# Expert weights laid out in 8 KB runs, and some idle matmuls issued in column groups

**Profiler page.** How to read it: one execution, slowest core, us unless ns; L and a number is a source line. 1 busy time by engine, 2 the same in 40 slices (tenths; PEclk the granted TensorE clock), 3 DMA queues, 4 the chain that set the end, 5 groups by cost and what they waited for, 6 DMA issues and landing times.

```text
span 1177.1 us, 12988 instructions
## 1 busy us (share of the span) xinstructions
PE 1046.6 (89%) x4612; PEld 555.6 (47%) x4613; DVE 517.1 (44%) x554; ACT 262.8 (22%) x375; POOL 352.8 (30%) x315
## 2 busy tenths in 40 slices
PE   7884595984999988999999999999999999699993
PEld 5672374752688743333333333333333333378772
DVE  2499999999455561010101001010101011999862
ACT  2422333234211100101101010101111012454551
POOL 3293949665000001222222121222222222412333
PEclk8996797987999979999999999999999999889997
DMA  8110100030800697999999999999999972723200
GB/s 249 36 36 1 53 1 1 0 143 0 339 36 36 223 391 267 392 391 394 396 396 394 397 393 389 386 395 389 396 392 388 381 288 95 309 81 117 76 36 36
DMA packets 116815, 268.35 MB, mean 228 GB/s; under 512 B 8072, under 2 KB 21416, under 8 KB 115760
## 3 DMA queue, kind: packets, MB, share of 16 engines
q1 hardware_dynamic: 108720, 250.63, 57.1%
q0 software_dynamic: 8064, 17.30, 4.1%
HBM read 255.57 MB, written 20.71 MB: 235 GB/s over the span
## 4 chain that ended last, share of the span: by engine, by line
PE 63%; DVE 28%; DMA 3%; issue 2%; ACT 2%; POOL 0%; POOLq 0%; SPq 0%; DVEq 0%; ACTq 0%
PE ps L1559 27%; PE ps L1578 14%; DVE acc L1099 14%; PE ps L392 5%; PE ps L393 5%; PE ps L394 5%; PE ps L1547 2%; PE ps L1568 1%; DVE xh L1335 1%; DVE yt L1337 1%; PE ps L1498 1%; DMA xh<-in_x_dram 1%; DMA hblk<-h_dram,gidx 1%; DVE wgl L1295 1%; DVE st L1340 1%
## 5 line engine op out<-in xcount | busy, mean ns | idle before, releaser
L1559 PE MATMUL ps<-gu_w,hTb 128*64 128x512 f32 x1504 | 333.1, 595 | 2.2 <-DVE hTb L1283 2.2
L1288 DVE TENSOR_TENSOR gact<-sg,ps 128x256 f32<-128x256 f32 x47 | 19.8, 421 | 490.1 <-ACT sg L934 490.1
L1559 PEld LDWEIGHTS ps<-gu_w,hTb 128*64 128x64 f32 x1504 | 104.2, 137 | 197.6 <-issue 196.6
L1099 DVE SCALAR_TENSOR_TENSOR acc<-uT,cur,acc 128x1024 f32<-128x1024 f32 x88 | 189.1, 2214 | 0.0
L1578 PE MATMUL ps<-wd_w,aT 128*64 128x512 f32 x576 | 131.5, 598 | 0.0
L736 POOL COPY gidx<-gtab 128x1 int32 (+1 forms) x49 | 9.0, 183 | 302.5 <-PE ps L1547 265.2
L392 PE MATMUL ps<-xTh,wch 128*128 128x512 f32 x192 | 83.6, 436 | 5.6 <-DVE wcl L1028 3.2
L934 ACT ACTIVATE sg<-ps 128x256 f32<-128x256 f32 x47 | 18.0, 383 | 308.3 <-PE ps L1559 308.3
L754 POOL DMA_INDIRECT y_dram<-yb,sidx x46 | 47.2, 1026 | 128.3 <-ACT yb L946 125.2
L393 PE MATMUL ps<-xTl,wch 128*128 128x512 f32 x192 | 79.2, 413 | 0.0
L394 PE MATMUL ps<-xTh,wcl 128*128 128x512 f32 x192 | 78.4, 409 | 0.0
(11 more groups left out here) (230 smaller groups left out, 1409.5 us busy)
## 6 DMA issues: line engine op xcount, KB each, us to landing
gu_w<-in_w_gate_dram SPq DMA_DIRECT2D x64, 1024.0 KB, 8.7
gu_w<-in_w_up_dram SPq DMA_DIRECT2D x64, 1024.0 KB, 8.7
wd_w<-in_w_down_dram SPq DMA_DIRECT2D x48, 1024.0 KB, 8.8
wd_a<-in_w_down_dram SPq DMA_DIRECT2D x8, 1024.0 KB, 8.2
yp<-y_dram SPq DMA_DIRECT2D x8, 1024.0 KB, 5.0
wcs<-in_w_in_dram SPq DMA_DIRECT2D x12, 512.0 KB, 4.2
xh<-in_x_dram SPq DMA_DIRECT2D x4, 1024.0 KB, 10.2
wor<-in_w_out_dram SPq DMA_DIRECT2D x4, 1024.0 KB, 8.2
```

Of the source, the lines that this page charges most:

```text
L1099: V.scalar_tensor_tensor(acc[:, :], uT[:, j:j + S], c[:, j:j + 1], acc[:, :], MUL, ADD).then_inc(conv_step, 1)
L1559: ins = T.matmul(ps[j * BT:(j + 1) * BT, 0, :].rearrange("q (c n) -> q c n", c=2), hTb[:, k % KH, k // KH, :], gu_w[s][:, k, :, j * (FE // ...
```

**Timings so far.**

- time, median of 3 runs: 1179.9 us (1176.57 to 1180.57)
- span of the profiled execution: 1177.1 us
- TensorE matmul (PE) busy: 1046.6 us, 89%
- TensorE weight load (PEld) busy: 555.6 us, 47%
- VectorE (DVE) busy: 517.1 us, 44%
- ScalarE (ACT) busy: 262.8 us, 22%
- GpSimd (POOL) busy: 352.8 us, 30%
- chain that ended last: PE 63%, DVE 28%, DMA 3%
- transfers: 268.35 MB in 116815 packets, mean 228 GB/s

**Computes.**

```python
def block_ffn(args):
    xblk, e = args
    return (jax.nn.silu(xblk @ w_gate[e]) * (xblk @ w_up[e])) @ w_down[e]
...
for i in range(DEPTH):
    z = x @ w_in[i]
    ...
    conv_out = conformer_conv(u_a, u_b, ...)      # 4 heads of 128 channels, 31 taps
    mix = jnp.concatenate([pool_out, conv_out], axis=-1) @ w_out[i]
    h = layer_norm(DN_ALPHA * x + mix, ln1_g[i], ln1_b[i])
    moe = hierarchical_moe(h, ...)
    y = layer_norm(DN_ALPHA * h + moe, ln2_g[i], ln2_b[i])
    ple = (p[i] @ w_ple_proj[i]) * jax.nn.sigmoid(y @ w_ple_gate[i])
    x = layer_norm(DN_ALPHA * y + ple, ln3_g[i], ln3_b[i])
```

**Change tried.** The rows of the contraction are dealt to the partitions in another order. Before, partition q of a gate or up piece held rows q, 128+q, 256+q and 384+q of its half, each a run of 2 KB; now it holds rows 4q to 4q+3, one run of 8 KB. A down piece goes from two runs of 4 KB a partition to one of 8 KB (in the slot that is split over two places, two of 4 KB stay). To fit, the stationary operand of the four transposes of `hblk` is read with a stride of 4 elements (16 bytes), and that of the two transposes of `gact` with a stride of 2 (8 bytes). In SBUF, gate and up of one k now lie 16 KB apart rather than 2 KB. Apart from this, the 17 idle matmuls before the last head become 4 whole ones, 8 rounds of four matmuls on 32 columns of the array each (moving 256, 512 or 128 columns), and 6 whole ones.

```diff
-        gu_w = [at(f"gu_w{s}", [P, KC, 2, FE], f32, RING + s * SLOT) for s in range(RING_SLOTS)]
+        gu_w = [at(f"gu_w{s}", [P, 2, KC, FE], f32, RING + s * SLOT) for s in range(RING_SLOTS)]
...
-            wg_v = w_gate[0].rearrange("(g e) (k q) f -> e g q k f", g=NG, q=P)
-            wu_v = w_up[0].rearrange("(g e) (k q) f -> e g q k f", g=NG, q=P)
-            wd_v = w_down[0].rearrange("(g e) (k q) d -> e g q k d", g=NG, q=P)
+            wg_v = w_gate[0].rearrange("(g e) (h q c) f -> e g h q (c f)", g=NG, h=2, q=P)
+            wu_v = w_up[0].rearrange("(g e) (h q c) f -> e g h q (c f)", g=NG, h=2, q=P)
+            wd_v = w_down[0].rearrange("(g e) (h q c) d -> e g h q (c d)", g=NG, h=2, q=P)
...
-                    ks = slice(m // 2 * KH, (m // 2 + 1) * KH)
-                    load(gu_w[s][:, ks, m % 2, :], (wg_v, wu_v)[m % 2], ks)
+                    load(gu_w[s][:, m % 2, m // 2 * KH:(m // 2 + 1) * KH, :].rearrange("q k f -> q (k f)"),
+                         (wg_v, wu_v)[m % 2][bass.ds(e, 1), g, m // 2, :, :])
...
-            keep_warm(17, 2)
+
+            def keep_warm_groups(n, w, cols, of):
+
+                for _ in range(n):
+                    for j in range(P // w):
+                        T.matmul(ps[j * w:(j + 1) * w, 2, 0:cols], of[:, j * w:(j + 1) * w],
+                                 of.unsqueeze(1).broadcast_to([P, cols // P, P]), start=True, stop=True)
+
+            keep_warm(4, 2)
+            keep_warm_groups(4, 32, 256, ident[:, :])
+            keep_warm_groups(2, 32, 512, ident[:, :])
+            keep_warm_groups(2, 32, 128, ident[:, :])
+            keep_warm(6, 2)
...
-                for c in range(KC // 2):
-                    ins = T.transpose(bank(1)[:, c * P:(c + 1) * P], hblk[:, c * P:(c + 1) * P], ident[:, :])
+                for c in range(KH):
+                    ins = T.transpose(bank(1)[:, c * P:(c + 1) * P], hblk[:, :].rearrange("t (q c) -> t c q", c=KH)[:, c, :], ident[:, :])
...
-                                       hTb[:, k % KH, k // KH, :], gu_w[s][:, k, :, j * (FE // 2):(j + 1) * (FE // 2)],
+                                       hTb[:, k % KH, k // KH, :], gu_w[s][:, :, k, j * (FE // 2):(j + 1) * (FE // 2)],
...
-                    ins = T.transpose(bank(2)[:, c * P:(c + 1) * P], gact[:, c * P:(c + 1) * P], ident[:, :])
+                    ins = T.transpose(bank(2)[:, c * P:(c + 1) * P], gact[:, :].rearrange("t (q c) -> t c q", c=KF // 2)[:, c, :], ident[:, :])
```

More of the change, by code:

```diff
@@ L73, in at @@
             return nc.alloc_sbuf_tensor_at(name, shape, dt, offset=offset)
-        gu_w = [at(f"gu_w{s}", [P, KC, 2, FE], f32, RING + s * SLOT) for s in range(RING_SLOTS)]
+        gu_w = [at(f"gu_w{s}", [P, 2, KC, FE], f32, RING + s * SLOT) for s in range(RING_SLOTS)]
         wd_w = [at(f"wd_w{s}", [P, KF, D], f32, RING + s * SLOT + GU) for s in range(RING_SLOTS)]
-        gu_w.append(at(f"gu_w{RING_SLOTS}", [P, KC, 2, FE], f32, FIX))
+        gu_w.append(at(f"gu_w{RING_SLOTS}", [P, 2, KC, FE], f32, FIX))
         top = [FIX]
@@ L461, in _, with load @@
             sp.dma_start(xh[:, 0:TT // 2, :], x_v[:, 0:TT // 2, :]).then_inc(x_again[0], 16)
-            wg_v = w_gate[0].rearrange("(g e) (k q) f -> e g q k f", g=NG, q=P)
-            wu_v = w_up[0].rearrange("(g e) (k q) f -> e g q k f", g=NG, q=P)
-            wd_v = w_down[0].rearrange("(g e) (k q) d -> e g q k d", g=NG, q=P)
+            wg_v = w_gate[0].rearrange("(g e) (h q c) f -> e g h q (c f)", g=NG, h=2, q=P)
+            wu_v = w_up[0].rearrange("(g e) (h q c) f -> e g h q (c f)", g=NG, h=2, q=P)
+            wd_v = w_down[0].rearrange("(g e) (h q c) d -> e g h q (c d)", g=NG, h=2, q=P)
             def piece(v, s, m, turn=0):
                 e, g = NG_TURN * turn + v // NG, v % NG
-                def load(dst, src, ks):
-                    sp.dma_start(dst, src[bass.ds(e, 1), g, :, ks, :].rearrange("a q k n -> (a q) k n")).then_inc(part_in[s][m], 16)
+                def load(dst, src):
+                    sp.dma_start(dst, src.rearrange("a q n -> (a q) n")).then_inc(part_in[s][m], 16)
                 if m < 4:
-                    ks = slice(m // 2 * KH, (m // 2 + 1) * KH)
-                    load(gu_w[s][:, ks, m % 2, :], (wg_v, wu_v)[m % 2], ks)
-                elif s < RING_SLOTS:
-                    ks = slice((m - 4) * KF // 2, (m - 3) * KF // 2)
-                    load(wd_w[s][:, ks, :], wd_v, ks)
+                    load(gu_w[s][:, m % 2, m // 2 * KH:(m // 2 + 1) * KH, :].rearrange("q k f -> q (k f)"),
+                         (wg_v, wu_v)[m % 2][bass.ds(e, 1), g, m // 2, :, :])
+                    return
+                src = wd_v[bass.ds(e, 1), g, m - 4, :, :]
+                if s < RING_SLOTS:
+                    load(wd_w[s][:, (m - 4) * KF // 2:(m - 3) * KF // 2, :].rearrange("q k d -> q (k d)"), src)
                 elif m == 4:
-                    load(wd_a[:, 0:KF // 2, :], wd_v, slice(0, KF // 2))
+                    load(wd_a[:, 0:KF // 2, :].rearrange("q k d -> q (k d)"), src)
                 else:
-                    load(wd_a[:, KF // 2:KF - 1, :], wd_v, slice(KF // 2, KF - 1))
-                    load(wd_b[:, :].unsqueeze(1), wd_v, slice(KF - 1, KF))
+                    load(wd_a[:, KF // 2, :], src[:, :, 0:D])
+                    load(wd_b[:, :], src[:, :, D:2 * D])
             sp.wait_ge(conv_out, HEADS)
```

**Forecast.** The prediction took TensorE to bound the expert stage, where the change mainly acts. It added 16 us for the strided transposes, and 0 for the idle matmuls, to 1179.9 us: about 1196 us, 8 times in 10 within 1177 to 1208.

**Outcome.** The kernel now needs 0.57% more time.

The changed kernel takes 1185.38 us (median of 4 runs, 1185.08 to 1187.21) against 1178.72 us for the kernel before, timed beside it (median of 4 runs, 1176.57 to 1180.57). The ratio is 1.0057, with a 95% interval of 1.0042 to 1.0073: slower by 0.57%, or 6.7 us. The profiled execution took 1185.4 us, with a span of 1183.3 us, 6.2 us longer than the span before.

A forecast was written before the change was run, and what follows sets the result against it.

The forecast's parts named there:

- TensorE bounds the expert stage, fuller packets remove nothing: Expert stage: TensorE matmuls busy all 100.00 us from 600 to 700 us, none waiting for weights; faster DMA saves nothing.
- Longer packets holding up the gathers: Weight transfers: longer packets could hold up the gathers and make the kernel slower still; no size given.
- The strided load sets the pace of the four hblk transposes, 0.3 to 0.4 us for each block: Expert stage, hblk transposes: strided stationary loads add 0.3 to 0.4 us per block, 14 to 19 us over about 48 blocks.
- the way to stay near 1180 us: Expert-stage transposes: the strided loads hide behind the transposes' matmuls, so the time stays near 1180 us.
- The gact transposes lose 0 to 2 us: Expert stage, gact transposes: with a stride of half as much they should lose little, 0 to 2 us.
- The idle matmuls count 0, plus or minus 2 us: Idle matmuls before the last head: they fit in the gap and change little, 0 plus or minus 2 us.
- the prediction's fastest outcome: Strided loads hide wholly and idle matmuls raise the last head's clock, saving up to 4 us: 1176 us.
- the term of 16 us: Expert-stage transposes: the 16 us for strided reading that the prediction added to 1179.9 us.

**Why the prediction was right in direction and wrong in size.**

**The main cause of the measured outcome.** The kernel became slower by 0.57% because the transposes of `hblk` and `gact` now load their data with a stride. A load of 128 columns takes 212 ns instead of 140, and TensorE, which bounds the expert stage, needs 11.72 us for a block instead of 11.56. From the third block's transposes to the last down product of the stage that is 7.44 us (532.78 us instead of 525.34). With the transposes read in order and the rest of the change kept, the kernel took 1176.8 us, ratio 0.9997; with the strided transposes alone, it took 1185.27 us, ratio 1.0069. The profiles show 6.2 us between the spans rather than 7.44 because the changed kernel came to its third block 1.1 us sooner and took 0.2 us less after the last down product. The head start dates from long before the experts: the changed kernel's first long run of convolution taps began at 57.06 us, that of the kernel before at 58.41. That start moved between 55.45 and 59.75 us over the six traces, although the compute code ahead of it is the same in all.

**"TensorE bounds the expert stage, fuller packets remove nothing" held.** The weights came at 417 GB/s instead of 395, and with the 8 KB runs but the transposes in order the stage took the same 525.34 us as before, from its third block on. The gain went into waiting. The sync engine's queue, behind its weight loads, waits for the last down product. This is that wait in the kernel before, and then in the changed kernel:

```profile
SPq L568 <- PE ps L1578: 27.6, 1, 27.6
...
SPq L569 <- PE ps L1591: 43.0, 1, 43.0
```

Not all of the 15.4 us is the gain of the transfers, as a longer stage lengthens the wait too: it was 36.5 us with the strided transposes alone. With the 8 KB runs and the transposes in order, where the stage is as long as before, it was 41.9 us. The queue was done with its loads earlier and stood longer. Longer packets holding up the gathers, which the prediction named as a risk, had no effect after the second block. The first two blocks took 19.5 us in both traces with the 8 KB runs, and of the four with the old ones three took 18.9 to 19.1 and one 20.6, so that a cost of half a microsecond there is possible, but not shown.

**"The strided load sets the pace of the four hblk transposes, 0.3 to 0.4 us for each block" is the step that failed.** It took the doubled time of a strided moving operand (0.43 to 0.85 us for 256 columns in both passes) as the measure for a stationary one. Two things were otherwise. The load grew by 72 ns for 128 columns, by half and not to double. And the load's duration doesn't set the pace: three of the four loads run while the matmul of the transpose before them runs, so that their growth is mostly hidden. The hblk group grew by 0.09 us, from 0.59 to 0.68. The first matmul of a group grew by 59 ns (the longest, 330 to 389 ns), the later ones by 12 (the median, 273 to 285 ns); with two first and four later ones for each block that makes 0.166 us, the 0.16 that was measured. With the stride only in the first transpose of each group, the stage from its third block on lost 5.31 us; with the stride in all the others it lost 1.99 us. That the loads would hide altogether, which the prediction named as the way to stay near 1180 us, was thus true of most of the growth of the later loads and not of the first. Why the first isn't loaded ahead wasn't tested; in the code a semaphore wait stands before each group. The 0.3 to 0.4 us itself was worked out from no row of a strided load.

**"The gact transposes lose 0 to 2 us" failed in the other direction.** Their group grew by 0.06 us, from 0.37 to 0.43, about 3 us over 47 blocks. With half the number of transposes and half the stride it costs two thirds of what the hblk group costs. Half the stride made no cheaper load (210 ns against 212), and what costs most is the first load of a group, of which each group has one.

The Trainium skill, page "SBUF — State Buffer", section "Door 1", says that full bandwidth wants two accesses in each 16-byte line. The prediction saw it borne out by the strided moving operand, which takes twice its time. The loads of the stationary operand do not bear it out: at a stride of 8 bytes, where two elements share such a line, the median load is 210 ns, and at 16 bytes 212 ns, against 140 in order. Here the measurement decides.

**"The idle matmuls count 0, plus or minus 2 us" held.** The granted clock from 275 to 283 us is 0.50 in both kernels. The last head's first product, for which TensorE waits on VectorE, and the first product of the output projection, in the kernel before and then in the changed one:

```profile
283.35 3.75 PE L1430 MATMUL ps<-yv,meanw 128*128 128x512 f32 x4 [15.68 <-DVE yv L1108]
...
300.48 0.47 PE L392 MATMUL ps<-woh,mh 128*128 128x512 f32 x1 [0.90 <-issue]
```

```profile
281.98 3.75 PE L1431 MATMUL ps<-yv,meanw 128*128 128x512 f32 x4 [17.50 <-DVE yv L1109]
...
299.11 0.47 PE L392 MATMUL ps<-woh,mh 128*128 128x512 f32 x1 [0.90 <-issue]
```

From the one to the other it is 17.13 us in both, so the new idle matmuls did not bring the clock up for the last head, as the prediction's fastest outcome had them do. They only made TensorE's wait longer, 17.50 us instead of 15.68. The kernel with all of the change but the strided transposes has the ratio 0.9997, with an interval of 0.9984 to 1.0009.

The sum therefore came out at 1196 us for a measured 1185.38. The direction, the stage and the instruction were right; the term of 16 us should have been 7. Its two terms were off in opposite directions, so the total hides a part of the error: the hblk groups, put at 14 to 19 us, cost about 4, and the gact groups, put at 0 to 2, cost about 3.

**What to carry to other kernels.**

When a layout is changed for the sake of the DMA, look at who reads it: if the DMA isn't what the stage waits for, its gain turns into waiting, while the price of the new reading order falls on the engine that bounds the stage. To price a slower weight load on TensorE, count in full the first load of each group, which here had no matmul of its group to hide behind, and only a little for the loads that follow it: here 59 ns against 12, for loads that had each grown by 70 ns or so. A duration for the moving operand is no price for the stationary one; take it from a row of the same kind.

**What the runs showed of the hardware.**

A strided load of 128 float32 columns took 210 to 212 ns (medians) against 140 in order, nearly the same for strides of 8 and 16 bytes. It delayed what followed by about 59 ns where it was the first of its group, and by about 12 ns where it followed another transpose. A moving operand read with a stride of 128 bytes took twice its time, 0.85 against 0.43 us.

The idle matmuls on 32 columns of the array ran side by side. The timeline of the changed kernel:

```profile
255.05 4.09 PE L1483 MATMUL ps<-ident 128*32 128x256 f32 x64
259.06 5.42 PE L1383 MATMUL ps<-ident 128*128 128x512 f32 x12
```

The first row takes together all 32 matmuls on 32 columns (16 with 256 moving columns, 8 with 512 and 8 with 128), 64 instructions. The second row has 6 whole matmuls of 512 moving columns, 12 instructions, 0.45 us for each with the tail of the last. The granted clock was 1.00 for both rows. At the second row's rate the first row's columns, as many as 36 such instructions move, would take about 16.3 us one after another and 4.1 us four at a time, an estimate from that row; from start to start they took 4.01 us. The Trainium skill, page "TensorE: Matmul & The Clock Gate", section "Why this matters for your kernels", says that small products whose outputs lie at partitions 32j run concurrently, and the row agrees.
